# Gate and up products of eight feed-forward turns as seven half products per 2x2 block, activations through DRAM

**Trace summary.** How to read it: one execution, slowest core, us unless ns; L and a number is a source line. 1 busy time by engine, 2 the same in 40 slices (tenths; PEclk the granted TensorE clock), 3 DMA queues, 4 the chain that set the end, 5 groups by cost and what they waited for, 6 DMA issues and landing times. The chain is left out here.

```text
span 3368.5 us, 44551 instructions
## 1 busy us (share of the span) xinstructions
PE 3187.0 (95%) x17002; PEld 2711.0 (80%) x17002; DVE 1777.2 (53%) x2872; ACT 990.7 (29%) x1947; POOL 1405.7 (42%) x1035
## 2 busy tenths in 40 slices
PE   5999989899999999999998999989898999999997
PEld 4798878788778888888886789878786888888886
DVE  8758977685653333333335467946776412212314
ACT  5267732461420000000003457732533200000003
POOL 0553223353444444444435463222453544444454
PEclk9999999999999999999999999999999999999999
DMA  8200050022122222211111200030031111111111
GB/s 331 85 1 1 1 180 32 18 89 78 44 69 88 87 87 87 93 62 62 62 44 39 88 1 1 1 132 26 23 110 63 56 44 50 44 50 50 44 56 50
DMA packets 69518, 213.18 MB, mean 63 GB/s; under 512 B 6784, under 2 KB 19072, under 8 KB 67968
## 3 DMA queue, kind: packets, MB, share of 16 engines
q1 hardware_dynamic: 58480, 170.36, 14.8%
q10 hardware_dynamic: 10896, 40.92, 3.5%
HBM read 191.86 MB, written 19.40 MB: 63 GB/s over the span
## 5 line engine op out<-in xcount | busy, mean ns | idle before, releaser
L211 PE MATMUL ps<-h_hi,f_whi 128*128 128x512 f32 (+1 forms) x1760 | 650.4, 370 | 3.5 <-DVE f_gated L3427 3.5
L212 PE MATMUL ps<-h_lo,f_whi 128*128 128x512 f32 (+1 forms) x1760 | 648.4, 368 | 0.0
L213 PE MATMUL ps<-h_hi,f_wlo 128*128 128x512 f32 (+1 forms) x1760 | 647.8, 368 | 0.0
L3234 POOL TENSOR_TENSOR f_whi<-f_wraw,small 128x1024 fp32r<-128x1024 f32 x130 | 250.3, 1925 | 559.7 <-PE ps L213 532.9
L3427 DVE TENSOR_TENSOR f_gated<-f_gated,ps 128x512 f32<-128x512 f32 (+1 forms) x110 | 69.6, 634 | 766.7 <-PE ps L213 765.4
L3438 DVE SCALAR_TENSOR_TENSOR x_res<-ps,mod,x_res 128x512 f32<-128x512 f32 (+1 forms) x448 | 308.0, 689 | 236.0 <-PE ps L213 235.3
L211 PEld LDWEIGHTS ps<-h_hi,f_whi 128*128 128x128 f32 x1760 | 332.3, 189 | 60.8 <-DVE f_gated L3427 3.9
L212 PEld LDWEIGHTS ps<-h_lo,f_whi 128*128 128x128 f32 x1760 | 332.3, 189 | 55.8 <-issue 1.0
L213 PEld LDWEIGHTS ps<-h_hi,f_wlo 128*128 128x128 f32 x1760 | 332.0, 189 | 55.5
L211 PE MATMUL ps<-f_ahi,f_whi 128*128 128x512 f32 (+1 forms) x896 | 338.1, 377 | 5.1 <-DVE x_res L3438 5.1
L3236 POOL TENSOR_TENSOR f_wlo<-f_wraw,f_whi 128x1024 fp32r<-128x1024 f32 x130 | 328.7, 2529 | 10.2
(11 more groups left out here) (325 smaller groups left out, 6454.6 us busy)
## 6 DMA issues: line engine op xcount, KB each, us to landing
f_wraw<-in_w_ffn SPq DMA_DIRECT2D x130, 512.0 KB, 3.5
ada_w<-in_w_ada SPq DMA_DIRECT2D x56, 512.0 KB, 6.1
later_w<-in_w_ada ACTq DMA_DIRECT2D x56, 512.0 KB, 3.3
o_wraw<-in_w_out SPq DMA_DIRECT2D x28, 512.0 KB, 3.5
wrawc<-in_w_in SPq DMA_DIRECT2D x24, 512.0 KB, 4.0
wrawab<-in_w_in SPq DMA_DIRECT2D x12, 512.0 KB, 4.5
x_res<-x_spill SPq DMA_DIRECT2D x6, 1024.0 KB, 8.0
x_res<-in_xT SPq DMA_DIRECT2D x8, 640.0 KB, 7.4
```

What stands on the lines that cost most here:

```text
L211: pe.matmul(out, w_hi, h_hi, start=first, stop=False)
L212: pe.matmul(out, w_hi, h_lo, start=False, stop=False)
L213: return pe.matmul(out, w_lo, h_hi, start=False, stop=last)
L3234: pool.tensor_tensor(hi, w.raw[par][:, :], one, ALU.mult).then_inc(rounded, 1)
```

**Starting point.**

| quantity | value |
|---|---|
| median of 3 runs | 3369.97 us (3367.06 to 3371.18) |
| the profiled execution, its own time | 3370.45 us |
| its span in the trace | 3368.5 us |
| PE busy | 3187.0 us (95%) |
| PE weight loads busy | 2711.0 us (80%) |
| VectorE, ScalarE, GpSimd busy | 1777.2, 990.7, 1405.7 us |
| mean granted TensorE clock | 0.981 |
| moved by DMA | 213.18 MB, mean 63 GB/s |

**Task.**

```python
D_MODEL = 1024
SEQ = 1024
CTX_LEN = 256
D_FF = -(-8 * D_MODEL // (3 * 256)) * 256      # 2816

def swiglu(h, w_gu, w_down):
    gate, up = jnp.split(h @ w_gu, 2, axis=-1)
    return (jax.nn.silu(gate) * up) @ w_down

        mod = jax.nn.silu(c) @ w_ada[l] + b_ada[l]
        mod_c = jax.nn.silu(c_ctx) @ w_ada[l] + b_ada[l]
        ...
        x = layer_norm(DEEPNORM_ALPHA * x + g2 * swiglu(x * (1 + sc2) + sh2, w_gu[l], w_down[l]), ln2_g[l], ln2_b[l])
        if not last:
            ctx = layer_norm(DEEPNORM_ALPHA * ctx + cg2 * swiglu(ctx * (1 + csc2) + csh2, w_gu[l], w_down[l]),
                             ln2_g[l], ln2_b[l])
```

**Modification.** Turns 0, 1 and 10 stay as they were. For the columns of turns 2 to 9 the gate and the up block of one column are seen as a 2x2 matrix of quarters (gate or up, lower or upper half of the 1024 input features), and the two 512-token chunks as the other 2x2 matrix. Sixteen steps ("pairs") each make gate and up of one column with seven products of four feature tiles, in Winograd's form, where eight stood; the context's 256 tokens go through plain products (g1, g2, h1, h2). VectorE forms the sums of weights s1 to s4 and recombines the products, ScalarE rounds, GpSimd makes the rests. Four sums of activations T1 to T4 are made once per layer, in the place of x, which is stored to DRAM meanwhile. The gated activations of each pair are stored to DRAM. Then nine turns of down products alone read them back, and a last whole turn follows. The loads of w_ada move to SyncE's queue, between the others, with two tiles in most pairs and 3, 3, 2, 2, 4, 4, 4, 4 and 0 in the down turns. The loops are written out. Core of the diff (numbering of `i` in the down turns: 1 to 9; `end` is 10):

```diff
+    ORDER = [(0, t) for t in range(SC2 + KT)] + [(1, t) for t in range(G1)]
+    SWITCH = SC2 + KT
...
+        corner = pl.hi_f32[:, 0:KT // 2, 512:1024]
+        self.w, self.cond = corner[:, 0:2, :], corner[:, 2:4, :]
...
+    def in_pair(self, p):
+        return range(2 * (p - 1), 2 * p) if p else range(0)
+    def in_turn(self, i):
+        first = 2 * (SevenProducts.COUNT - 1)
+        counts = (3, 3, 2, 2, 4, 4, 4, 4, 0)
+        return range(first + sum(counts[:i - 1]), first + sum(counts[:i]))
...
+    def load(self, sp, n):
+        if n == self.SWITCH:
+            self.condition(sp, 1)
+        if n:
+            sp.wait_ge(self.done, n)
+        sp.dma_start(self.w, self.pl.a["w_ada"][self.l, self.ORDER[n][1]].rearrange("p (a n) -> p a n", a=2)) \
+            .then_inc(self.w_in, 16)
+    def product(self, dve, n):
+        c, tile = self.ORDER[n]
         dve.wait_ge(self.cond_ready, c + 1)
-        dve.wait_ge(self.w_in, i * (16 * self.PER_TURN[c]) +
-                    16 * (s - self.FIRST_TURN[c] * self.PER_TURN[c] + c * self.TILES[0] + 1))
-        dve.scalar_tensor_tensor(out=self.w[:, :], in0=self.w[:, :], scalar=1.0, in1=self.cond[:, :],
-                                 op0=ALU.mult, op1=ALU.mult,
-                                 accum_out=self.pl.mod[:, self.tile(c, i, s), c:c + 1]).then_inc(self.done, 1)
+        dve.wait_ge(self.w_in, 16 * (n + 1))
+        dve.scalar_tensor_tensor(out=self.w, in0=self.w, scalar=1.0, in1=self.cond, op0=ALU.mult, op1=ALU.mult,
+                                 accum_out=self.pl.mod[:, tile, c:c + 1]).then_inc(self.done, 1)
...
+class SevenProducts:
+    HALF = KT // 2
+    COUNT = 16
+    FIRST = 2
...
+        self.products = [m for m in ("m1", "m6", "m5", "m7", "m2", "g1", "g2", "m4", "h1", "h2", "m3")
+                         if short or m[0] == "m"]
...
+        self.quarter = {"a11": g[:, 0:n], "a12": g[:, n:2 * n], "a21": u[:, 0:n], "a22": u[:, n:2 * n]}
...
+    def store(self, sp, p):
+        self.gated_done(sp, p)
+        s = p % 2
+        sp.dma_start(self.pl.act_dram[:, p + 2, 0:self.width], self.gated[s][:, 0:self.width]) \
+            .then_inc(self.act_out[s], 16)
...
+        act.dma_start(pl.corner_dram[:, 0], raw(self.corner(pl.hi))).then_inc(self.corner_out, 16)
+        act.dma_start(pl.corner_dram[:, 1], raw(self.corner(pl.lo))).then_inc(self.corner_out, 16)
+        for n in range(KT):
+            act.wait_ge(down_taken, first + n)
+            act.dma_start(pl.x_dram[:, n, 0:self.width], pl.x[:, n, 0:self.width]).then_inc(self.x_out[n // 4], 16)
...
+    def quarter_of(self, t, k, c):
+        return raw(t[:, self.HALF * k:self.HALF * (k + 1), 512 * c:512 * (c + 1)])
+    def t1(self, dve):
+        pl, q = self.pl, self.quarter_of
+        spare, out = self.t_spare[1], self.t_sum[1]
+        dve.tensor_tensor(spare, q(pl.hi, 0, 1), q(pl.hi, 0, 0), ALU.subtract).then_inc(self.t_part, 1)
+        dve.tensor_tensor(out, q(pl.lo, 0, 1), q(pl.lo, 0, 0), ALU.subtract).then_inc(self.t_part, 1)
+        dve.wait_ge(self.t_part, 2)
+        dve.tensor_tensor(out, out, spare, ALU.add).then_inc(self.t_in, 1)
...
+    def rest_of_form(self, pool, f, p):
+        src = self.quarter[f] if f in self.quarter else self.s2[:, :] if f == "s2" else self.sum_of[f]
+        self.wait_rounded(pool, f, p)
+        pool.tensor_tensor(self.flat(self.lo[f]), src, raw(self.flat(self.hi[f])), ALU.subtract) \
+            .then_inc(self.formed, 1)
...
+        dve.tensor_tensor(self.sum_of["s1"], self.quarter["a21"], self.quarter["a22"], ALU.add) \
+            .then_inc(self.summed, 1)
...
+    def tensor(self, pe, p):
+        pl, half = self.pl, self.HALF
+        def product(name, f, x_hi, x_lo, out, first=True, final=True):
+            self.wait_formed(pe, f, p)
+            for k in range(half):
+                mm = three_pass(pe, out, self.hi[f][:, k, :], self.lo[f][:, k, :], x_hi[:, k, :], x_lo[:, k, :],
+                                first and k == 0, final and k == half - 1)
+            mm.then_inc(self.made, 1)
+        def plain(k, t0, tn):
+            rows = slice(half * k, half * (k + 1))
+            return pl.hi[:, rows, t0:t0 + tn], pl.lo[:, rows, t0:t0 + tn]
+        def turned(j):
+            if p == 0:
+                pe.wait_ge(self.t_split, j)
+            return self.t_hi[j], self.t_lo[j]
+        def short(name, f, k, up, first, final=True):
+            if not self.last:
+                product(name, f, *plain(k, SEQ, CTX), self.bank(p, 3)[:, CTX * up:CTX * (up + 1)], first, final)
+        if p >= 2:
+            self.wait_result(pe, "c11", p - 2)
+        product("m1", "a11", *plain(0, 0, 512), self.bank(p, 0), True)
+        if p >= 2:
+            self.wait_result(pe, "c21", p - 2)
+        product("m6", "s2", *turned(2), self.bank(p, 1), True)
+        if p >= 2:
+            self.wait_result(pe, "c12", p - 2)
+        product("m5", "s1", *turned(1), self.bank(p, 2), True)
+        self.wait_result(pe, "u2", p)
+        product("m7", "s3", *turned(3), self.bank(p, 1), True)
+        pe.wait_ge(self.a_in, p + 1)
+        product("m2", "a12", *plain(1, 0, 512), self.bank(p, 0), True)
+        if p >= 2 and not self.last:
+            self.wait_result(pe, "gate_short", p - 2)
+        short("g1", "a11", 0, 0, True, False)
+        short("g2", "a12", 1, 0, False)
+        self.wait_result(pe, "u3", p)
+        product("m4", "a22", *turned(4), self.bank(p, 1), True)
+        if not self.last:
+            self.wait_silu(pe, "silu_short", p)
+        short("h1", "a21", 0, 1, True, False)
+        short("h2", "a22", 1, 1, False)
+        self.wait_result(pe, "c22", p)
+        product("m3", "s4", *plain(1, 512, 512), self.bank(p, 2), True)
...
+    def scalar(self, act, p, between=None):
+        more = p + 1 < self.COUNT
+        gated = self.gated[p % 2]
+        self.wait_made(act, "m1", p)
+        if p:
+            self.wait_silu(act, "silu0", p - 1)
+        act.activation(self.a[:, :], self.bank(p, 0), ACT.Copy).then_inc(self.a_in, 1)
+        if more:
+            for f in ("s2", "s1", "s3"):
+                self.round_form(act, f, p + 1)
+        self.wait_result(act, "c11", p)
+        act.wait_ge(self.act_out[p % 2], 16 * (1 + p // 2))
+        act.activation(gated[:, 0:512], self.a[:, :], ACT.Silu).then_inc(self.silued, 1)
+        if more:
+            self.round_form(act, "a11", p + 1)
+        if not self.last:
+            self.wait_made(act, "g2", p)
+            act.activation(gated[:, SEQ:TOK], self.bank(p, 3)[:, 0:CTX], ACT.Silu).then_inc(self.silued, 1)
+        if more:
+            self.round_form(act, "a12", p + 1)
+            for f in ("a22",) if self.last else ("a21", "a22"):
+                self.round_form(act, f, p + 1)
+        if between is not None:
+            between()
+        self.wait_result(act, "c12", p)
+        act.activation(self.u2[:, :], self.u2[:, :], ACT.Silu).then_inc(self.silued, 1)
+        if more:
+            self.round_form(act, "s4", p + 1)
+    def vector(self, dve, p, between=()):
+        more = p + 1 < self.COUNT
+        gated = self.gated[p % 2]
+        between = list(between)
+        def add(name, out, left, bank, needs):
+            self.wait_made(dve, needs, p)
+            dve.tensor_tensor(out, left[:, :], self.bank(p, bank), ALU.add).then_inc(self.combined, 1)
+        dve.wait_ge(self.a_in, p + 1)
+        if p:
+            self.wait_result(dve, "gate1", p - 1)
+        add("u2", self.u2[:, :], self.a, 1, "m6")
+        if more:
+            self.sum_s1(dve, p + 1)
+            self.sum_s2(dve, p + 1)
+        self.wait_result(dve, "u2", p)
+        add("u3", self.u3[:, :], self.u2, 1, "m7")
+        add("v", self.u2[:, :], self.u2, 2, "m5")
+        self.wait_result(dve, "u3", p)
+        dve.wait_ge(self.act_out[p % 2], 16 * (1 + p // 2))
+        add("c22", gated[:, 512:1024], self.u3, 2, "m5")
+        if more:
+            self.sum_s3(dve, p + 1)
+        if between:
+            between.pop(0)()
+        add("c11", self.a[:, :], self.a, 0, "m2")
+        add("c21", self.u3[:, :], self.u3, 1, "m4")
+        self.wait_result(dve, "c21", p)
+        self.wait_silu(dve, "silu0", p)
+        dve.tensor_tensor(gated[:, 0:512], gated[:, 0:512], self.u3[:, :], ALU.mult).then_inc(self.combined, 1)
+        self.wait_result(dve, "v", p)
+        add("c12", self.u2[:, :], self.u2, 2, "m3")
+        if more:
+            self.sum_s4(dve, p + 1)
+        if not self.last:
+            self.wait_made(dve, "h2", p)
+            self.wait_silu(dve, "silu_short", p)
+            g = gated[:, SEQ:TOK]
+            dve.tensor_tensor(g, g, self.bank(p, 3)[:, CTX:2 * CTX], ALU.mult).then_inc(self.combined, 1)
+        self.wait_silu(dve, "silu1", p)
+        self.wait_result(dve, "c22", p)
+        dve.tensor_tensor(gated[:, 512:1024], gated[:, 512:1024], self.u2[:, :], ALU.mult) \
+            .then_inc(self.combined, 1)
+        if between:
+            between.pop(0)()
...
```

(231 more changed lines are left out.)

263 lines of the change are left out of this document (224 added, 39 removed).

**Estimate beforehand.** The prediction took PE to bound the feed-forward: 88 us saved, less 10 for sums, 10 for steps into the down turns and 62 for modulation tiles, left 6 us gained, 3364 us, between 3325 and 3400.

**After the run.** New time over old: 1.0111, so slower.

The kernel after takes 3406.18 us (median, 3405.38 to 3407.52) beside 3368.99 us for the one before in the same comparison: ratio 1.0111, 95% interval 1.0093 to 1.0128. It is slower, by 37 us.

A forecast was written before the change was run, and what follows sets the result against it.

The forecast's parts named there:

- What the seven products save: Feed-forward pairs: 12 of 96 matmuls of 512 columns removed per pair, 2.76 us; 88 us over 32 pairs, all on PE's path.
- Pairs without stops: Feed-forward pairs: about 14 new vector operations below 0.75 us fit in a pair's 19 to 25 us, so no stops.
- Sums of activations, and the step into the down turns: Making T1 to T4 adds about 5 us per layer; entering down turns adds about 3 us, first layer, and 7, second.
- The modulation tiles, forecast at 62 us: First layer's down turns: late second activation load stops PE 14 us in four four-tile turns (56); two three-tile turns lose 3 each.
- The clock: Only in the slower case: PE comes back from each long stop at a lower clock, 8 us more.
- The strongest way to the other side: PE stops about 1 us per pair for sums behind late weight loads, plus lower clock: 32 + 8 us, 3404 us; slower 0.34.

**Why the prediction was wrong.**

The forecast was 3364 us between 3325 and 3400, faster more likely than slower; the kernel took 3406.2 us, slower by 37. Of the 42 us between the two, 31 are the modulation tiles in the first layer's down turns and 12 to 13 what is lost outside them, at the sums of activations and the step into the down turns for the most part.

The main cause of the measured outcome is the 26 modulation tiles that go through the first layer's down turns. With them left out, and part of the second layer's modulation with them, the kernel took 3313.5 us, 92.7 us less than the change and 1.7% less than the kernel before. The eight turns with tiles fell from between 30.9 and 44.4 us to 29.9 us for the first and 28.3 us for the others. For 66.4 of the 92.7 us it is not what the tiles are but where they stand in two in-order queues: with all tiles kept, both activation loads issued ahead of them and their products spaced among the adds, the kernel took 3339.8 us.

Point by point:

- **What the seven products save: right.** The forecast counted 12 matmuls of 0.230 us in each of 32 pairs, 88 us. Making one half product twice in each pair lengthened every pair by 2.72 us and the kernel by 88 us (3494.3 us, one execution). The spacing is 0.2267 us, so the count gives 87 us.
- **Pairs without stops: right.** They last 24.84 and 19.04 us; PE was busy for 391.60 of 392 us from 1048 to 1440 us and for 300.00 of 300 us from 2787 to 3087 us.
- **Sums of activations, and the step into the down turns: too small by 12 to 13 us.** The forecast had 5 us per layer for the sums and 3 and 7 us for the steps, 20 in all. In the trace PE waits 5.9 us for the sums in the first layer and 8.2 in the second, and 4.7 and 7.0 us at the steps, 25.8 in all. Without the tiles the kernel still gained only 55 of the 88 us, so all that is not the tiles costs about 33 us. The 7 us beside the waits were not taken apart; the granted clock was 0.85 around each step in the second layer, which can be part of them.
- **The modulation tiles, forecast at 62 us: the step that failed.** They cost 92.7 us. The forecast followed one in-order queue, SyncE's: the fourth tile's load waits for a product at the turn's end, the second activation load stands behind it, then rest and split. That chain is in the trace: PE stops for 13.0 to 13.1 us in each of the four turns with four tiles, against 14 forecast (these turns became 62.7 us longer together, against 56), and for 2.1 us in each of the two with three, against 3. What it did not follow was VectorE's queue. It took a product of a tile as something that fits between adds, and priced the turns with two tiles at nothing and those with three at 3 us. Beside the run without tiles the first four turns lost 11.1, 7.1, 6.5 and 2.6 us, 27.3 in all against 6. In the first of them VectorE stood 6.4 us before a tile while adds were due, and PE stood 5.9 us for these adds; the tile came together with x, which was on its way back from DRAM (391 GB/s in the first 15 us), a reason that no run tested by itself. PE has two banks for the down products, so a wait of VectorE soon becomes one of PE. In the kernel before VectorE stood 77.8 us before 50 tiles too, but between gate and up matmuls, where it cost PE little: turns with eight tiles took 84.4 us, those with four 83.1.
- **The two causes overlap, and the second lay under the first.** Mending the order of the loads alone took away PE's 56.5 us of waits for the split, and 55.6 us of waits for adds appeared instead of 15.5: 3395.5 us, only 11 less. Spacing the products alone gave 3361.5 us, 45 less. A wait that the trace names is the last one to end, not the only one.
- **The clock.** PE's waits in the first layer's down stretch are 77 us, and 4.7 of them are there without tiles; so some 72 of the 92.7 us are waits. The other 20 are had by subtraction only; the lower clock behind the waits fits them, but its price was not measured by itself. The granted clock was 0.90 from 1470 to 1766 us, and 1.00 in the same stretch with no tiles. After each stop of 13 us matmuls of 256 columns started 0.21 us apart, at the 1.2 GHz level, where 0.12 is usual at 2.4 GHz. The forecast's sum had nothing for this loss; only its other case named it, at 8 us. The Trainium skill, page "TensorE: Matmul & The Clock Gate", section "HAM oscillation — how this bites in real kernels", tells of a kernel whose waits for DMA let the clock fall and make each next step start cold, each time anew. The trace agrees: every one of the four long stops is followed by matmuls at the lower level.
- **The strongest way to the other side named 3404 us, near the measured time, but by the wrong term.** It put 32 us on stops in the pairs, which did not occur, and 8 on the clock; that it came near is luck.

The split by layer agrees with this: the feed-forward of the second layer, with no tiles, became 23.0 us shorter, that of the first 60.2 us longer.

What stays open: why the best form with all tiles is still 26 us above the one without them (its first down turn takes 38.3 us where 29.9 is had without tiles, the others 1.5 to 3.3 us more than 28.3; 16.3 us of it are PE's waits for adds), and what the 7 us are that the four waits at the sums and steps leave of the 33 us outside the tiles.

**What to carry to other kernels.**

Work that was free in the gaps of a long turn has to be placed anew when the turn is cut: in the kernel before, turns with eight tiles took 84.4 us and turns with four 83.1, while after it four tiles added 15 to 16 us to a turn of 28. For every single-buffered load follow the round load, product, next load through each in-order queue that it stands in: what waits behind its issue, and what waits behind its use. Where a trace names one wait, price the next one under it before counting the first as gain.

**What the hardware showed.**

Unexpected was how even the stop and its aftermath are: four stops of about 13 us, each followed by matmuls at half the clock, stand in turns that are 15.1 to 16.1 us longer than without tiles. The median load of a tile of 512 KB landed 4.0 us after its issue, yet while x, activations and weights came in at 382 to 405 GB/s (1440 to 1460 us) VectorE could use the first tile only 12 us after its issue at 1451.64.
